# One loop of sixteen gated units for the short input's front, and token tiles loaded by another queue

### What is the reference?

```python
def mixer_ab(h, w_in, sgu_gain, w_s, b_s, w_out):
    p = h @ w_in                       # h: RMSNorm of x, width 1024
    u = jax.nn.gelu(p[..., :D_A])      # D_A = 512
    v = jax.nn.gelu(p[..., D_A:2 * D_A])
    f = p[..., 2 * D_A:]
    v = rmsnorm(v.reshape(Bn, S, A_HEADS, A_HEAD_DIM), sgu_gain)
    vc = v.reshape(Bn, S // CHUNK, CHUNK, A_HEADS, A_HEAD_DIM)      # CHUNK = 128
    s = jnp.einsum('hpq,bnqhd->bnphd', w_s, vc) + jnp.transpose(b_s)[None, None, :, :, None]
    a = u * s.reshape(Bn, S, D_A)
    fr = f.reshape(Bn, S, B_GROUPS, B_GROUP_DIM).astype(jnp.float32)
    ff = jnp.fft.fftn(fr, axes=(1, 3), norm='ortho').real.astype(h.dtype).reshape(Bn, S, D_B)
    return jnp.concatenate([a, ff], axis=-1) @ w_out
```

### What was edited?

- The two "ab" phases of the short input become one loop of sixteen units, in the order half, head pair, token group.
- Its norms are taken in eight tiles of 256 tokens where there were six of 341 or 342; tiles 4 and 6, and 5 and 7, share one root. Input tiles are ordered among the weight pieces by first use; gvec, CD and the constants are issued by ScalarE's queue; the fourth piece of the Fourier weight has a buffer of its own.
- In every "ab" phase VectorE's scaling of v comes one unit later than its sum.
- The fold has two sets of buffers, and comes in units 6 to 9; the DFT products come in units 11 to 16.
- Token tiles 2 to 127 of the long input are loaded by ScalarE's queue, two tiles ahead, once GpSimd has cast the tile in that buffer. The slots of the 128 tiles are spread otherwise over the phases.

```diff
-    NWF = 4
+    NWF = 3
-    U1S = [(4, 24, 4), (24, 48, 8), (48, 114, 11), (114, 138, 6), (138, 204, 24), (204, 228, 17), (228, 252, 7),
-           (252, 276, 2), (276, 300, 21), (300, 324, 8), (324, 390, 12), (390, 414, 8)]
+    U1S = [(4, 24, 4), (24, 48, 9), (48, 114, 12), (114, 138, 9), (138, 204, 24), (204, 228, 14), (228, 252, 7),
+           (252, 276, 4), (276, 300, 15), (300, 324, 7), (324, 390, 13), (390, 414, 10)]
...
+    ROUND = [(0,), (1,), (2,), (3,), (4, 6), (5, 7)]
+    SQUARE = {1: 3, 3: 4, 4: 6, 5: 5, 6: 7}
+    ROOT = {1: 3, 4: 4, 6: 5}
+    APPLY = {1: 3, 4: 4, 5: 6, 6: 5, 7: 7}
+    PROJ = {3: (6, 7), 6: (8, 12), 7: (9, 13), 8: (10, 14), 9: (11, 15)}
+    FOLD = {6: 0, 7: 1, 8: 2, 9: 3}
...
+        halves = (0, 1) if ph.slab == "p" else (ph.half,)
+        return [(h, vt, grp) for h in halves for vt in range(2) for grp in chunk_groups(ph.slab, h)]
...
-        return {6: range(0, 4), 7: range(4, 8), 8: range(8, 16)}.get(u, ())
+        return {11: (0, 1), 12: (2, 3), 13: (4, 5), 14: (6, 7), 15: (8,), 16: range(9, 16)}.get(u, ())
...
         def background(g):
             it = slot.get(g)
-            if it and it[0] == "z":
-                if it[1] + 3 < 128:
-                    load_xt(it[1] + 3)
-            elif it:
+            if it and it[0] == "p":
...
             if ph.kind == "start":
                 x_tile("p", 0, 0)
-                for dst, src in ((gvec[:, :], gvec_d[:, :]), (CDt[:, :], CD_d[:, :])):
-                    eng.dma_start(out=dst, in_=src).then_inc(*g_in.tick("all"))
                 for g_ in range(NWF):
-                    if g_ == 3:
-                        x_tile("p", 0, 1)
-                        q.wait_ge(pool_done, ("piece", 0))
-                    eng.dma_start(out=WST[g_ % NST], in_=wfT_d[g_]).then_inc(*stage_in[g_ % NST].tick(g_))
-                for i in range(4):
+                    eng.dma_start(out=WST[g_], in_=wfT_d[g_]).then_inc(*stage_in[g_].tick(g_))
+                eng.dma_start(out=SCRF[:, 0:1024], in_=wfT_d[3]).then_inc(*wft_in.tick("all"))
+                x_tile("p", 0, 1)
+                x_tile("p", 0, 2)
+                for i in range(3):
                     stage_piece()
-                x_tile("p", 0, 2)
...
-                for i in range(4):
-                    stage_piece()
-                for i in range(3):
-                    x_tile("p", 1, i)
+                x_tile("p", 0, 3)
+                stage_piece()
+                x_tile("p", 1, 0)
+                stage_piece()
+                x_tile("p", 1, 2)
+                stage_piece()
+                stage_piece()
+                x_tile("p", 1, 1)
+                x_tile("p", 1, 3)
+                stage_piece()
...
+        def bg_load(g):
+            i = prep.get(g - 1)
+            if i is not None and i + 2 < 128:
+                q.wait_ge(pool_done, ("xn", i))
+                eng.dma_start(out=XT[i % 2], in_=xtok[:, i + 2, :]).then_inc(*xt_in[i % 2].tick(i + 2))
...
         def bg_tail(g):
+            bg_load(g)
             if g in prep:
                 item_square(prep[g])
...
-                        q.wait_ge(pool_done, ("vr", pi, u))
...
-                        for s_ in range(ns):
...
+                    if 1 <= u <= nu:
+                        scale_v(u - 1)
...
                     if pi == 1:
-                        if u + 2 < 8:
-                            proj(u + 2)
-                    elif pi == 2:
-                        if u < 4:
-                            proj(8 + u)
-                            proj(12 + u)
-                        for j in dft_tasks(u):
-                            dft(j)
+                        if u in SQUARE:
+                            first_sums(SQUARE[u])
+                        for i in PROJ.get(u, ()):
+                            proj(i)
+                        for i in dft_tasks(u):
+                            dft(i)
```

More of the change, by code:

```diff
@@ L294, in build_once @@
     wfs_in = sem("wfs_in", 16)
+    wft_in = sem("wft_in", 16)
     phases = phase_list()
@@ L346, in block, with rounds, gated @@
         return r0, r1, max(min(r, 128 - r) for r in range(r0, r1))
[L348 to L358, removed]
+    ROUND = [(0,), (1,), (2,), (3,), (4, 6), (5, 7)]
[4 more added lines that the diff above has]
+    FOLD = {6: 0, 7: 1, 8: 2, 9: 3}
+    def rounds(t):
+        r = [k for k in ROUND if t in k][0]
+        return r, r.index(t)
+    def gated(ph):
+        halves = (0, 1) if ph.slab == "p" else (ph.half,)
+        return [(h, vt, grp) for h in halves for vt in range(2) for grp in chunk_groups(ph.slab, h)]
     def dft_tasks(u):
-        return {6: range(0, 4), 7: range(4, 8), 8: range(8, 16)}.get(u, ())
+        return {11: (0, 1), 12: (2, 3), 13: (4, 5), 14: (6, 7), 15: (8,), 16: range(9, 16)}.get(u, ())
     def units(ph):
@@ L369, in units @@
         if ph.kind == "ab":
-            return 2 * len(chunk_groups(ph.slab, ph.half))
+            return len(gated(ph))
         if ph.kind == "u3":
@@ L380, in side @@
             return None
-        u0 = 2 - ph.half
+        u0 = 3 - 2 * ph.half
         lo, hi = U3S[2 * ph.half]
@@ L396, in norm_tiles @@
         elif stage == "ab":
-            for a, b in split3(half * 1024, half * 1024 + 1024):
+            for a, b in [(half * 1024 + i * 256, half * 1024 + i * 256 + 256) for i in range(4)]:
                 out.append((X[:, :, off + a:off + b], HF[half][:, :, a - half * 1024:b - half * 1024], b - a))
@@ L474, in load_xt @@
         def load_xt(i):
[L475 to L478, removed]
+            q.wait_ge(pe_done, ("dft", 11))
             eng.dma_start(out=XT[i % 2], in_=xtok[:, i, :]).then_inc(*xt_in[i % 2].tick(i))
@@ L575, in x_tile @@
                 return
-            if t == 3:
+            if t == 3 and slab == "s":
                 a = 0 if half == 0 else 2179
@@ L667, in prog_sp @@
                     for u in range(2 * ng + 1):
[L668 to L672, removed]
+                        if ph.half == 0 and u in (1, 3, 5):
+                            y_roll(pi, u // 2)
+                        if ph.half == 0 and u in (4, 6, 8):
+                            x_tile("s", 1, u // 2 - 2)
+                        if ph.half == 0 and u == 9:
                             x_tile("s", 1, 3)
@@ L873, in prog_act @@
             if kind == "start":
+                for dst, src in ((gvec[:, :], gvec_d[:, :]), (CDt[:, :], CD_d[:, :])):
+                    eng.dma_start(out=dst, in_=src).then_inc(*g_in.tick("all"))
+                eng.activation(out=RS[0][:, 0:1], in_=epsT[:, 0:1], func=AF.Ln).then_inc(*act_done.tick())
                 start_square(q, eng, 0)
+                for dst, src in ((gainbc[:, :], gainbc_d[:, :]), (bsbc[:, :], bsbc_d[:, :]),
+                                 (SCRF[:, 2560:3072], wsT_d[:, :]), (W1[:, :], W1_d[:, :]), (sgn[:, :], sgn_d[:, :])):
+                    eng.dma_start(out=dst, in_=src).then_inc(*const_in.tick("all"))
+                q.wait_own(act_done)
                 start_root(q, eng, 0)
-                q.wait_ge(pool_done, ("piece", 3))
                 for ct in range(8):
@@ L892, in prog_act @@
                         roll_root(pi, t)
-                for u in range(2 * len(groups)):
+                for u in range(len(todo)):
                     if pi == 1:
-                        proj_evac(q, eng, u)
-                    if front(pi, u) is not None:
-                        start_square(q, eng, front(pi, u))
+                        for i in {0: (4, 5), 4: (6, 7)}.get(u, ()):
+                            proj_evac(q, eng, i)
+                        if u in SQUARE:
+                            start_square(q, eng, SQUARE[u])
+                        if u == 11:
+                            q.wait_ge(const_in, "all")
                     norm_head(pi, u)
@@ L924, in prog_act @@
                     norm_tail(pi, u)
-                    if front(pi, u) is not None:
-                        start_root(q, eng, front(pi, u))
-                    for k in dft_tasks(u) if pi == 2 else ():
+                    if pi == 1 and u in ROOT:
+                        start_root(q, eng, ROOT[u])
+                    for k in dft_tasks(u) if pi == 1 else ():
                         if DFT_BY[k] == "act":
                             dft_evac(q, eng, act_done, k)
-                for k in dft_tasks(8) if pi == 2 else ():
+                for k in dft_tasks(len(todo)) if pi == 1 else ():
                     if DFT_BY[k] == "act":
                         dft_evac(q, eng, act_done, k)
-                for u in (2 * len(groups) - 1, 2 * len(groups)):
+                for u in (len(todo) - 1, len(todo)):
                     h = side(ph, u)
@@ L1161, in roll_apply, with first_apply @@
                 dve_done.name(("rsfree", r))
+        def first_apply(t):
+            src, dst, w = norm_tiles(("ab", "p", t // 4))[t % 4]
+            q.wait_ge(act_done, ("rs", 0, rounds(t)[0][0]))
+            for c in range(8):
```

(129 more changed lines are left out.)

113 lines of the change are left out of this document (51 added, 62 removed).

### What did one profiled run look like?

How to read it: one execution, slowest core, us unless ns; L and a number is a source line. 1 busy time by engine, 2 the same in 40 slices (tenths; PEclk the granted TensorE clock), 3 DMA queues, 4 the chain that set the end, 5 groups by cost and what they waited for, 6 DMA issues and landing times.

```text
span 3054.7 us, 62095 instructions; the slowest of 8 cores (3024.6 to 3054.7 us)
## 1 busy us (share of the span) xinstructions
PE 2845.4 (93%) x20486; PEld 1910.7 (63%) x20592; DVE 1857.2 (61%) x3711; ACT 1570.3 (51%) x2752; POOL 1053.8 (34%) x1380
## 2 busy tenths in 40 slices
PE   4778999999898789999999899999999999999998
PEld 3545666666565456666666676666666666666666
DVE  3544784685265468647743547865864667864973
ACT  3424773786444567738653425643651324653762
POOL 2345775565543457732210221311320001320321
PEclk9889999999999999999999999999999999999999
DMA  6248899566776579969986722222222122222332
GB/s 172 91 114 245 254 272 294 166 187 197 245 234 203 157 215 278 282 227 273 295 263 163 206 68 85 75 81 70 77 81 73 59 80 71 75 86 64 111 129 56
DMA packets 187482, 486.90 MB, mean 159 GB/s; under 512 B 21408, under 2 KB 65824, under 8 KB 186656
## 3 DMA queue, kind: packets, MB, share of 16 engines
q1 hardware_dynamic: 187168, 482.92, 51.7%
HBM read 374.85 MB, written 108.00 MB: 158 GB/s over the span
## 4 chain that ended last, share of the span: by engine, by line
PE 72%; DMA 7%; DVE 6%; issue 5%; ACT 4%; POOL 4%; SPq 1%; DVEq 0%; ACTq 0%; POOLq 0%
PE PS L1847 36%; PE PS L1819 20%; PE PS L1871 8%; DMA Z_s<-ZOB 2%; PE PS L1893 2%; DMA XTB<-xtok_s 2%; PE PS L1547 2%; DMA XR<-xT_p 1%; DVE SCRF L1337 1%; PE PS L1566 1%; DVE SCRF L1308 1%; ACT SCRF L989 1%; PE PS L1738 1%; POOL XNB L1438 1%; PE PS L1604 1%
## 5 line engine op out<-in xcount | busy, mean ns | idle before, releaser
L1847 PE MATMUL PS<-HR,WBF 128*128 128x344 bf16 (+3 forms) x8448 | 1261.1, 310 | 11.4 <-DVE SCRF L1308 9.3
L1308 DVE SCALAR_TENSOR_TENSOR SCRF<-PS,fcw_t,SCRF 128x342 f32<-128x342 f32 (+3 forms) x2112 | 1073.7, 568 | 244.2 <-ACT SCRF L989 241.0
L1847 PEld LDWEIGHTS PS<-HR,WBF 128*128 128x128 bf16 x8448 | 817.8, 97 | 436.5 <-issue 13.7
L1508 POOL TENSOR_TENSOR BR<-SCRF 128x341 bf16<-128x341 f32 (+2 forms) x528 | 439.7, 835 | 1237.4 <-ACT SCRF L974 1211.5
L989 ACT ACTIVATE SCRF<-PS,fcb_t,fcw_t 128x342 f32<-128x342 f32 (+3 forms) x1056 | 615.2, 634 | 418.6 <-PE PS L1847 352.3
L1819 PE MATMUL PS<-BR,WBF 128*128 128x342 bf16 (+3 forms) x5040 | 756.4, 310 | 12.2 <-POOL BR L1489 5.2
L1819 PEld LDWEIGHTS PS<-BR,WBF 128*128 128x128 bf16 x5040 | 492.2, 98 | 263.9 <-issue 16.0
L1282 DVE TENSOR_TENSOR XR<-PS,XR 128x342 f32<-128x342 f32 (+2 forms) x360 | 177.9, 511 | 494.7 <-PE PS L1819 494.6
L1871 PE MATMUL PS<-HR,WBF 128*128 128x343 bf16 (+4 forms) x2304 | 350.7, 312 | 15.0 <-DVE BR L1343 14.8
L1871 PEld LDWEIGHTS PS<-HR,WBF 128*128 128x128 bf16 x2304 | 225.0, 98 | 139.5 <-issue 20.5
L974 ACT ACTIVATE SCRF<-SCRF 128x341 f32<-128x341 f32 (+2 forms) x528 | 256.9, 487 | 25.1 <-DVE SCRF L1308 22.8
(11 more groups left out here) (147 smaller groups left out, 1876.6 us busy)
## 6 DMA issues: line engine op xcount, KB each, us to landing
WBF<-wd_up SPq DMA_DIRECT2D x132, 512.0 KB, 3.5
XTB<-xtok_s SPq DMA_DIRECT2D x128, 512.0 KB, 5.9
WSR<-up_w SPq DMA_DIRECT2D x88, 512.0 KB, 6.8
Z_s<-ZOB SPq DMA_DIRECT2D x128, 256.0 KB, 5.5
WBF<-wd_dn SPq DMA_DIRECT2D x44, 704.0 KB, 4.3
wd_up<-WBF SPq DMA_DIRECT2D x44, 512.0 KB, 7.9
WBF<-wd_mc SPq DMA_DIRECT2D x24, 768.0 KB, 4.4
WSR<-dn_w SPq DMA_DIRECT2D x32, 512.0 KB, 6.9
```

What stands on the lines that cost most here:

```text
L1308: eng.scalar_tensor_tensor(out=dst[:, 0:n_], in0=PS[:, b * 512 + tap:b * 512 + tap + n_], scalar=fw[:, tap, j:j + 1], in1=dst[:, 0:n_], op ...
L1508: eng.tensor_tensor(out=BIG[:, i, t0 - o0:t1 - o0], in0=SG[u % 2][:, 0:n_], in1=CV[u % 3][:, 0:n_], op=ALU.mult).then_inc(*pool_done.tick( ...
L1847: m = eng.matmul(bank(b, hn), lhsT=wb[:, hf * 1024 + c * 128:hf * 1024 + (c + 1) * 128], rhs=H[:, c, t0 - 1 - hb:t1 + 1 - hb], start=(c == ...
```

### How long did it take before?

| | before |
|---|---|
| median of 3 runs | 3055.33 us (3046.6 to 3515.73) |
| the profiled execution's own time | 3056.34 us |
| its span | 3054.7 us, cores 3024.6 to 3054.7 us |
| TensorE busy | 2845.4 us (93%) |
| VectorE busy | 1857.2 us (61%) |
| ScalarE busy | 1570.3 us (51%) |
| GpSimd busy | 1053.8 us (34%) |

### What did the forecast say?

TensorE was taken to bound the kernel except in its first 217 us, where it waits. Front 25 us and token tiles with slots 10 us, together 35 us, took 3055 to 3020 us, range 2994 to 3048.

### Did it help?

The kernel now needs 4.3% more time.

| | before | after |
|---|---|---|
| median | 3054.21 us | 3177.97 us |
| ratio of after to before | | 1.0428, 95% interval 1.0382 to 1.0475 |
| the profiled execution's span | 3054.7 us (core 2) | 3196.8 us (core 5) |
| TensorE busy, rest of the span | 2845.4 and 209.3 us | 2922.5 and 274.3 us |
| mean granted clock, by core | 0.981 to 0.988 | 0.962 to 0.974 |

The change makes the kernel 4.3% slower. The profiled execution of the changed kernel is its slowest (3198.3 us, the others 3176.2 to 3181.2).

A forecast was written before the change was run, and what follows sets the result against it.

The forecast's parts named there:

- The front: First 217 us, where TensorE waits for loads, then for the gate's round trip: 25 us less (12 + 13).
- 12 us of earlier data: Up to about 84 us, held by the loads: loading by first use brings data some 12 us sooner.
- 13 us of less idle time: From 80 to 200 us, held by the gate's round trip: about half of TensorE's 30.6 us idle taken back.
- Token tiles and slots: Token tiles' loads and TensorE's 34.5 us wait for ScalarE's copies: ScalarE-issued loads and thinner slots give 10 us less.
- The thinner slots: Slots of the token tiles: said to help, within the 10 us shared with ScalarE's loads, no size of their own.
- The way to the other side: ScalarE's wait for GpSimd's cast before each load delays copies: 60 us, so about 3080 or 3105 us; slower: 0.03.
- A chance of 3%: Whole kernel: the chance given to the outcome slower, 0.03, against 0.90 for within 2%.

The follow-up runs named there:

- the kernel 2.1% faster: The changed kernel with its token tiles loaded by SyncE as before, front and slots as changed: 2982.4 us, 2.1% below the kernel before.

### Why was the prediction wrong?

The main cause: ScalarE was made to wait, one unit after each token tile's slot, for a GpSimd cast that could only begin after a SiLU which ScalarE itself had issued in that very unit. In the ConvFFN's up phases the two engines thus ran in turn, with ScalarE idle for 4.4 us in a stop of the trace, from the end of a SiLU at 664.0 us to its next copy at 668.4 us. With this wait alone, and the loads still on SyncE, the kernel took 1.0312 times the time before, where without it it took 0.979 times (on another chip, beside its own kernel before). With the load moved one unit later it took 1.003, and three units after the slot in place of one, 0.9859. ScalarE's idle time before its ConvFFN copies, by the cast, was 192.5 us (41 times) on core 6 with one unit and 121.9 us (37 times) with two; with three, all of ScalarE's waits for the cast together are 18.5 us. GpSimd's chain ends 3.9 us behind the SiLU, and ScalarE went through an added unit in 1.4 us, so one more was too few.

- **The front, 25 us less.** Forecast as 12 us of earlier data and 13 us of less idle time. With the front alone changed the kernel took 3019.0 us against 3045.5: 26.5 us, of the 35 by which the trace has the front's last product sooner. In the trace TensorE is busy 102.5 us between 40 and 160 us where it was 83.3 before, at a full clock from 80 us on. Right in size; how it splits between data and gate was not measured.
- **Token tiles and slots, 10 us less.** This is the step that failed. It said that loads issued by ScalarE don't stand behind SyncE's other waits, and the sum put ScalarE's new wait for the buffer at nothing. The wait for the loads did shrink, from 87.6 to 15.2 us. But the wait for the buffer went along with the load, from a queue where it cost TensorE little (in the kernel 2.1% faster SyncE waits 254.0 us for the same cast, and TensorE 8.1 us for ScalarE's copies) into a program that feeds TensorE. And with the load three units after the slot, where ScalarE's stops are gone, it waits 93.7 us for the loads again: the shorter wait was had only together with the stops. The loads by ScalarE, one unit after the slot, cost 165 us on the kernel before (3210.7 against 3045.5 us).
- **The thinner slots**, in the same 10 us, were under-sized: with everything else equal they took the time from 3019.0 to 2982.4 us, 37 us. TensorE's wait for ScalarE's copies of the transform's results was 31.2 us without them and 8.1 us with them; the rest was not followed.
- **The way to the other side** named the right mechanism, ScalarE waiting for GpSimd's cast, but sized it by another wait, TensorE's for ScalarE's copies: 2.0 us each, for 30 tiles, 60 us. Each stop ahead of a ConvFFN copy is 4.7 us (177.6 over 38), and 49 of the 128 new slots lie in up phases, where GpSimd's item stands behind the multiply. The price of a new wait is the length of the chain that it waits for. The trace of the kernel before had it: SiLU, then GpSimd's 0.8, 0.2, 0.6, 0.6 and 1.0 us with their gaps, against a unit of 2.4 us. A chance of 3% was far too low for a wait that stood as a new line in the diff. ScalarE's program had a wait for an earlier tile's cast before, too, ahead of each square of a token tile; there it cost 3.0 us on core 6. What was new is its place, one unit behind the slot.
- **What the prediction lacked: the clock.** On the cores whose traces have all products in both kernels, core 1 took 130.3 us longer, and TensorE was idle for 87.6 and busy for 42.7 us of that, for the same work but 16 products more (core 3: 137.0, 101.9 and 35.1; core 7: 117.5, 79.4 and 38.1; core 5, the slowest one: 165.9, 96.8 and 69.1). The difference in the table of the result, 65 us idle and 77 busy, is between different cores, and the trace of the one before lacks 106 of its 20592 products. So some two thirds of the loss are idle time, and the rest is the same products at a lower clock: the ConvFFN's up products took 316 ns on average in place of 309 on core 6 (1308.4 and 1257.9 us in all), at a mean clock of 0.971 to 0.974 on six cores where it was 0.981 to 0.988. A stop can cost TensorE more than its length. On core 6 of the changed kernel TensorE stood from 708.1 to 711.4 us, and then was granted this clock (the last number but two):

```profile
712.00:713.00 1.00, 1.00 (x8) 0.62 (x6) 0.26 (x1) 1.00 (x3) 0.00 (x0) 0.85 0.07 20
713.00:714.00 1.00, 1.00 (x5) 0.57 (x4) 1.00 (x3) 0.54 (x2) 0.26 (x1) 0.50 0.66 246
...
715.00:716.00 1.00, 0.85 (x3) 0.43 (x3) 0.00 (x0) 0.00 (x0) 0.82 (x2) 0.50 0.11 20
716.00:717.00 1.00, 1.00 (x8) 0.60 (x7) 0.00 (x0) 0.00 (x0) 1.00 (x2) 0.94 0.89 315
```

  That is its level of 1.2 GHz for about 3 us, with 3 to 5 products in each us where 8 or 9 go through at 2.4 GHz. Not every stop is followed by it: TensorE stood again from 718.4 to 720.7 us, and kept 1.00 behind that. With the same loads three units after the slot, and so without the stops, the mean clock is 0.98 to 0.99 again, and that product takes 309 ns.

Together by the runs: front -26.5 us, slots -36.6 us, and for the loads by ScalarE, with their wait, about +193 us are left to the measured 4.3% (3045.5 x 1.0428 = 3175.8, against 2982.4). On the kernel before the same loads cost 165 us; why it is more with the new front and slots was not followed.

The Trainium skill ("DMA: Bandwidth & Descriptors", "Issuing engines are not separate DMA queues") says that starting DMAs from several engines saves only the sequencer's time for issuing them. These runs agree: with the wait out of the way, the kernel with ScalarE's loads was not measured faster than the one with SyncE's (0.9859 and 0.979 of the time before, on different chips).

### What carries over to other kernels?

Before a DMA is moved to a computing engine's program, look at the waits that go with it: what costs little on SyncE stops every activation behind it on ScalarE. Follow the awaited result back: if it hangs on something that the same engine has just issued, put the wait as many units later as the other engine's chain is long, counted in units of the engine that waits (here a chain of 3.9 us against 1.4 us of ScalarE's, and not the 2.4 us that a unit takes TensorE). And test bundled changes one by one; here two good parts, worth 2.1% together, were hidden under one bad line.

### What did the runs show of the hardware?

There is a second kind of low clock, which is not the one behind a stop. On cores 4 and 5 of the changed kernel the granted clock was 0.81 for some 160 us in which TensorE did not stop; busy time by stretch on core 5 (length, each engine, granted clock, DMA share, GB/s):

```profile
700.00:800.00 100.00, 73.82 (x437) 43.91 (x438) 54.37 (x108) 58.56 (x110) 44.06 (x63) 0.93 0.39 124
800.00:900.00 100.00, 89.67 (x503) 53.98 (x502) 33.87 (x71) 46.84 (x68) 37.72 (x61) 0.82 0.51 162
900.00:1000.00 100.00, 100.00 (x561) 60.86 (x560) 39.85 (x69) 35.24 (x59) 47.26 (x60) 0.81 0.79 229
1000.00:1100.00 100.00, 95.79 (x640) 61.66 (x638) 60.70 (x117) 48.79 (x75) 37.79 (x53) 1.00 0.73 216
```

From 900 to 1000 us TensorE never stops, and yet is granted 0.81; core 6 has 1.00 there and gets 637 products through in 95.27 us, where core 5 needs 100 us for 561. This is no mean of the two levels of 1.2 and 2.4 GHz: every stretch of 10 us from 850 to 1000 us, and every one of 2 us from 900 to 912 us, shows 0.81, and the single products are all slow by the same share. One group of products from 900 to 1000 us on core 5 and on core 6 (shortest, median and longest, in ns):

```profile
L1919 PE MATMUL PS<-HR,WBF x390: 345/350/353, 928.7 to 999.8; 128*128 128x343 bf16 x91, 128*128 128x341 bf16 x44, 128*128 128x342 bf16 x40, 128*128 128x340 bf16 x20
...
L1919 PE MATMUL PS<-HR,WBF x543: 305/308/311, 912.6 to 1000.0; 128*128 128x343 bf16 x95, 128*128 128x342 bf16 x42, 128*128 128x341 bf16 x30, 128*128 128x340 bf16 x14
```

These two cores were the slowest of this execution (3190.7 and 3196.8 us against 3159.8 to 3173.3); 0.19 of 160 us is 30 us, an estimate of what it cost them. Why only they were held there, and whether the stops before have a part in it, isn't shown by these traces; in the other executions of this kernel no core's mean clock was below 0.970.
